# Windowed attention: the values of two items are weighed in one stretch, and moved out together

## The chip, the cores and the metric

The kernel runs on one NeuronCore of one Trainium2 chip. The metric is the device time of one execution in microseconds, and less is better. Instructions are issued to five engines: TensorE (PE in the rows; its weight loads are shown apart as PEld), VectorE (DVE), ScalarE (ACT), GpSimd (POOL) and SyncE (SP, which here only issues DMAs). They meet through semaphores.

## The reference, cut to what matters

One encoder layer over 1024 prompt and 512 sample tokens. A combined projection feeds two attention mixers; an output projection and an expert-choice mixture of experts follow. Only the mixers matter here:

```python
# A) differential attention, 4 heads, two softmax maps each, all keys of the sequence
logits = einsum('bqhmd,bkhmd->bhmqk', q, k) * scale + bias
p = softmax(logits); attn = p[:, :, 0] - lam * p[:, :, 1]
out_a = rmsnorm(einsum('bhqk,bkhe->bqhe', attn, v)) * (1 - lambda_init)
# B) windowed attention, 8 query heads, 2 key/value heads, |i-j| <= 128, sink logit per head
e = exp(logits - m); p = e / (sum(e) + exp(s - m))
out_b = einsum('bngrqk,bnkgd->bnqgrd', p, vb)
```

## The kernel before

All arithmetic is in float32, with the query and key operands of the scores in a split or rounded form. The program has four stages: projections, attention, output projection with router, experts. The change touches attention, which the trace has from about 350 to 650 us.

Attention works through 12 blocks of 128 queries, 8 of the prompt and 4 of the sample. A block has 8 items: four differential ones (DA below; even `k`, one per head) and four windowed ones (WA; odd `k`), of which each covers a pair of heads (m = 0 and 1), one with each of the two value heads. So there are 96 items, 48 of each kind, strictly alternating. `it.nth` numbers the items of one kind from 0 to 47. A DA item has 1024 keys in the prompt and 512 in the sample; a WA item 3 x 128 keys, or 2 x 128 in the first and the last block of a sequence (the edge blocks).

Every engine runs its own software pipeline, written out by hand. At step n TensorE does, in this order: the scores of item n, the transposes of the probabilities of item n-3 (`transpose_probs`), the transpose of the normed output of item n-7 if that is DA (`transpose_output`), and `weigh_values` of item n-4, the product of probabilities and values. So an odd step ends with a transpose of a DA output and then the values of a WA item, and the scores of the next DA item come right behind. ScalarE does at step n: `mix` (item n-7, DA: the transposed output, from PSUM into `mixed`), `mix_window` (item n-5, WA: two copies of 64 partitions x 128 from PSUM into `mixed`), `evacuate_pT` (item n-3: transposed probabilities from PSUM), `square` (item n-5, DA), `exps` (item n). VectorE adds the bias and takes the maximum of item n (two instructions of line 894), after `scale_output` of item n-5, and then combines item n-1. GpSimd adds the two DA maps and norms the DA output.

Three waits matter in the text below. The transposed output lies in PSUM bank 1, which is also a bank of the DA scores (banks 0 and 1 for m = 0), so the scores of a DA item wait for the `mix` of the output that was transposed just before:

```python
if it.differential:
    ge(pe, mixed, it.nth - 3)
```

The exponentials wait for the maxima, and `transpose_output` waits for GpSimd's norm (`o_normed`).

A WA product is a row of float32 matmuls with 64 columns of values as weights, alternating between partitions 0 to 63 (m = 0) and 64 to 127 (m = 1) of bank 7; each float32 matmul is two records in the trace. All other matmuls of the stage use 128 columns of weights.

Of the kernel before, what the change touches and what calls it, by code (L numbers as in the profile page):

```python
# [26 lines left out]
ACT = mybir.ActivationFunctionType  # L27
AX = mybir.AxisListType

P = 128  # L30
D = 1024
# [110 lines left out]
def projections(p):  # L142
# [18 lines left out]
    with ExitStack() as st:  # L161
# [37 lines left out]
        norm1_loaded = sem("norm1_loaded")  # L199
        x_loaded = [sem(f"x_loaded{k}") for k in range(TPC)]  # L200
        slab_loaded = [sem(f"slab_loaded{i}") for i in range(2)]
        ident_zeroed = sem("ident_zeroed")
        ident_ready = sem("ident_ready")
        squared = sem("squared")
        eps_added = sem("eps_added")
        rstd_ready = sem("rstd_ready")
# [51 lines left out]
        with nc.Block() as block:  # L258
# [63 lines left out]

            @block.gpsimd
            def _(pool):
                pool.memset(p.minus_half[:, :], -0.5).then_inc(ident_zeroed, 1)
                pool.memset(p.d_eps[:, :], D * RMS_EPS).then_inc(ident_zeroed, 1)
                pool.memset(p.ident[:, :], 0.0).then_inc(ident_zeroed, 1)
                pool.memset(p.o_eps[:, :], P * SUBLN_EPS).then_inc(ident_zeroed, 1)
                pool.wait_ge(ident_zeroed, 4)
                pool.affine_select(out=p.ident[:, :], in_=p.ident[:, :], compare_op=ALU.not_equal, fill=1.0,  # L330
                                   base=0, pattern=[[-1, P]], channel_multiplier=1).then_inc(ident_ready, 1)

                def rstd(c, k):
                    t = TPC * c + k
# [249 lines left out]
            @block.tensor  # L584
            def _(pe):
                pe.sem_inc(projected, CREDIT)
                pe.wait_ge(ident_ready, 1)

                def make_bias(n):
                    if n == 0:  # L590
# [73 lines left out]
class Item:  # L664
# [3 lines left out]
    def __init__(self, r, k):  # L668
        self.r, self.k = r, k
        self.n = ROUND * r + k  # L670
        self.blk = 2 * r + k // 8
        self.differential = k % 2 == 0
        self.row = k % 8 // 2
        self.slot = self.row % 2
        self.stat = k % 8
        self.nth = (ROUND // 2) * r + k // 2
        self.nth_in_slot = 2 * self.blk + self.row // 2

    def back(self, lag):

# [25 lines left out]
def attention(p):  # L706
    nc, d = p.nc, p.dram
    Q_SLOTS = 4
    with ExitStack() as st:
# [4 lines left out]
        logits_da = p.sb("logits_da", [P, 2, 2, N_PROMPT], stack=st)  # L714
        logits_wa = p.sb("logits_wa", [P, 2, 2, 1 + 3 * P], stack=st)
        pT_da = p.sb("pT_da", [P, 8, P], stack=st)
        pT_wa = p.sb("pT_wa", [P, 6, P], stack=st)
        o_scaled_sb = p.sb("o_scaled_sb", [P, 4, P], stack=st)
        o_squares = p.sb("o_squares", [P, P], stack=st)
        stats = p.sb("stats", [P, 8, 16], stack=st)  # L720
# [25 lines left out]
        o_transposed = sem("o_transposed")  # L746
        mixed = sem("mixed")
        window_scaled = sem("window_scaled")
        window_mixed = sem("window_mixed")

        out_bank = bank(p, 6, P)
        turned_bank = bank(p, 1, P)
        window_out = bank(p, 7, 2 * P)

        def ge(eng, s, value):

# [32 lines left out]
        with nc.Block() as block:  # L789

            @block.sync
            def _(sp):
# [6 lines left out]
                def step(it):  # L799
                    if is_early(it):  # L800
                        if not it.differential:
                            load_window_bias(0)
                        return
                    slot = it.k % Q_SLOTS
                    ge(sp, scores_ready, 2 * (it.n - Q_SLOTS + 1))
                    sp.sem_inc(sp_waits_taken, 1)
                    row = it.row if it.differential else 4 + it.row
                    src = d["q"][row, bass.ds(it.blk, 1)].rearrange("a d n -> (a d) n")
                    for copy in range(2):
                        dst = q_parts[HD * copy:HD * (copy + 1), slot].rearrange("p m a n -> p (m a n)")  # L810
                        sp.dma_start(dst.bitcast(F32), src).then_inc(q_loaded[slot], 16)
                    if not it.differential:
                        if isinstance(it.n, int) and it.n == 3:
                            load_window_bias(1)
                        return
                    k0, width = it.keys()
                    own_blk = it.blk - k0 // P

                    if isinstance(it.n, int) and it.n in PREFETCH_AT:
                        sp.wait_ge(pv_done, PROMPT_ITEMS)  # L820
                        load_w_o(sp, p, PREFETCH_AT[it.n], w_o_unit(p, PREFETCH_AT[it.n]))

# [44 lines left out]
            def _(dve):  # L867
# [35 lines left out]
                                                 ALU.mult, ALU.min).then_inc(negmax_ready, 1)  # L903

                def scale_output(it):
                    dve.wait_ge(pv_done, it.n + 1)
                    dve.wait_ge(recip_ready, 3 * it.nth + 1)
                    ge(dve, o_transposed, it.nth - 1)
                    dve.tensor_scalar(o_scaled_sb[:, it.k % 4, :], out_bank, col(it, "recip"), None, ALU.mult
# [35 lines left out]
            def _(act):  # L945
                def evacuate_pT(it):
                    _, width = it.keys()
                    blocks = width // P // 2 if it.differential else width // P
                    ge(act, pv_done, it.n - 1)
                    for g in range(2):  # L950
                        act.wait_ge(transposed, 2 * it.n + g + 1)
                        dst = pT_da if it.differential else pT_wa
                        act.activation(dst[:, g * blocks:(g + 1) * blocks, :],
                                       bank(p, 4 + g, blocks * P).rearrange("p (b n) -> p b n", n=P), ACT.Copy
                                       ).then_inc(pT_ready, 1)
# [22 lines left out]

                def mix_window(it):

                    act.wait_ge(pv_done, it.n + 1)
                    for m in range(2):
                        half = slice(m * HD, (m + 1) * HD)
                        act.activation(p.mixed[half, 4 + it.row, bass.ds(it.blk * P, P)],
                                       window_out[half, m * P:(m + 1) * P], ACT.Copy).then_inc(window_mixed, 1)

                def step(it):
                    for lag, part in ((7, mix), (5, mix_window), (3, evacuate_pT), (5, square), (0, exps)):
                        o = it.back(lag)
                        if o is None or not exists(o) or (part in (mix, square) and not o.differential) \  # L990
                                or (part is mix_window and o.differential):
                            continue
                        part(o)

# [5 lines left out]
            def _(pe):  # L1000
# [44 lines left out]
                def weigh_values(it):  # L1045
                    k0, width = it.keys()
                    blocks = width // P
                    if it.differential:
                        ge(pe, o_scaled, it.nth)
                        for b in range(blocks):  # L1050
                            if b % (blocks // 2) == 0:
                                pe.wait_ge(pT_ready, 2 * it.n + 1 + b // (blocks // 2))
                            mm = pe.matmul(out_bank, pT_da[:, b, :], p.V[:, k0 // P + b, it.row * P:(it.row + 1) * P],
                                           start=(b == 0), stop=(b == blocks - 1))
                    else:
                        ge(pe, window_mixed, 2 * it.nth)
                        pe.wait_ge(pT_ready, 2 * it.n + 2)
                        v = p.V[:, :, :].rearrange("p t n -> p (t n)")
                        probs = pT_wa[:, 0:2 * blocks, :].rearrange("p (m b) n -> p m b n", m=2)
                        for b in range(blocks):  # L1060
                            at = (k0 + b * P) * (640 // P) + 512
                            for m in range(2):
                                half = slice(m * HD, (m + 1) * HD)
                                mm = pe.matmul(window_out[half, m * P:(m + 1) * P], v[:, at + m * HD:at + (m + 1) * HD],
                                               probs[:, m, b, :], start=(b == 0), stop=(b == blocks - 1))
                    mm.then_inc(pv_done, 1)

                def step(it):
                    for lag, part in ((0, scores), (3, transpose_probs), (7, transpose_output), (4, weigh_values)):
                        o = it.back(lag)  # L1070
                        if o is None or not exists(o) or (part is transpose_output and not o.differential):
                            continue
                        part(o)

# [1234 lines left out]
```

## Time and profile before

| what | value |
|---|---|
| median of 3 runs | 1768.44 us (1767.76 to 1770.37) |
| the profiled execution, its own time | 1769.51 us |
| its span in the trace | 1767.5 us |
| attention in the trace | some 350 to 650 us |
| TensorE busy, share of the span | 97% |
| granted clock of TensorE, mean | 0.989 |

Busy time of TensorE is from modelled ends and matmuls overlap, so a full row doesn't say that the array is at its peak: what tells is the distance from one start to the next. In rows of the timeline an instruction that runs on behind its like is merged with it (xcount), and a start in brackets has what ended the idle time before it.

### The profile page before, as it was taken

The numbers are of one execution on the slowest core, as the hardware profiler recorded it, in microseconds if no ns is written. First come the engines' busy times: TensorE is split into PE (matmuls) and PEld (weight loads), VectorE is DVE, ScalarE is ACT, GpSimd is POOL, SyncE is SP. The second block draws the span as 40 slices with busy tenths as digits, with TensorE's granted clock in tenths as the row PEclk, the third lists the DMA queues.
The fourth block names the chain that finished last, engine by engine and source line by source line (L and its number), as shares of the span: only waits on it lengthen the run. The fifth ranks groups of instructions, "written<-read, shape, count | busy, mean of one in ns | idle before, by whom it ended". The sixth has DMA issues, their size and how long they took to land.

```text
span 1767.5 us, 30770 instructions
## 1 busy us (share of the span) xinstructions
PE 1719.1 (97%) x10838; PEld 1557.7 (88%) x10838; DVE 1190.4 (67%) x2358; ACT 1072.5 (61%) x2140; POOL 389.9 (22%) x552
## 2 busy tenths in 40 slices
PE   9999999899999989999999999999999999999994
PEld 8789898688888878888999999999999999999994
DVE  4442533488888972137777877787777877778776
ACT  4343333389999973332466766666666666666665
POOL 1322402255555542221110011001110011100112
PEclk9999999999999999998999999999999999999997
DMA  7556645655545833334787787877868678677885
GB/s 237 131 165 196 190 126 153 165 162 156 148 152 148 217 109 113 117 113 157 255 274 241 256 268 234 271 242 256 278 221 274 242 266 272 226 261 255 268 269 225
DMA packets 203487, 367.17 MB, mean 208 GB/s; under 512 B 39055, under 2 KB 64655, under 8 KB 202831
## 3 DMA queue, kind: packets, MB, share of 16 engines
q1 hardware_dynamic: 190268, 320.92, 54.3%
q0 software_dynamic: 13120, 44.96, 9.9%
q8 instruction: 58, 0.95, 0.2%
q14 instruction: 41, 0.34, 0.1%
HBM read 321.67 MB, written 50.45 MB: 211 GB/s over the span
## 4 chain that ended last, share of the span: by engine, by line
PE 48%; DVE 2%; DMA 1%; ACT 1%; POOL 1%; issue 0%; DVEq 0%; SPq 0%; ACTq 0%; POOLq 0%
PE psum L2160 21%; PE psum L2162 10%; PE psum L2179 3%; PE psum L2180 3%; PE psum L2181 3%; PE psum L2182 3%; PE psum L2183 3%; PE psum L2145 1%; DMA own_rows<-x 1%; DMA x<-y_s,index 0%; PE psum L93 0%; DVE raw_weights L1860 0%; DVE top_at L1444 0%; DVE affT L1446 0%; DVE weight_parts L1793 0%
## 5 line engine op out<-in xcount | busy, mean ns | idle before, releaser
L2160 PE MATMUL psum<-x_parts,weight_parts 128*128 128x384 f32 x2048 | 583.5, 359 | 1.4 <-DVE x_parts L1838 1.4
L2162 PE MATMUL psum<-x_parts,weight_parts 128*128 128x192 f32 x2048 | 512.7, 250 | 0.0
L1793 DVE TENSOR_TENSOR weight_parts<-raw_weights,weight_parts 128x1024 fp32r<-128x1024 f32 x384 | 451.4, 1220 | 69.3 <-ACT weight_parts L1992 69.3
L1992 ACT ACTIVATE weight_parts<-raw_weights 128x1024 fp32r<-128x1024 f32 x384 | 381.7, 1055 | 23.4 <-DMA raw_weights<-in_w_gate 10.0
L2162 PEld LDWEIGHTS psum<-x_parts,weight_parts 128*128 128x128 f32 x2048 | 391.1, 191 | 0.6
L2160 PEld LDWEIGHTS psum<-x_parts,weight_parts 128*128 128x128 f32 x2048 | 384.2, 188 | 2.2 <-DVE x_parts L1838 1.6
L603 PE MATMUL psum<-x_hi,w_parts 128*128 128x512 f32 x624 | 193.4, 390 | 0.0
L1733 POOL DMA_INDIRECT x<-y_p,index x15 | 24.1, 1609 | 640.7 <-DVE y_s L1855 640.7
L2019 ACT ACTIVATE h_parts<-up_sum 128x192 fp32r<-128x192 f32 x128 | 46.6, 364 | 169.8 <-DVE up_sum L1808 169.6
L603 PEld LDWEIGHTS psum<-x_hi,w_parts 128*128 128x128 f32 x624 | 117.1, 188 | 26.8 <-issue 2.6
L1219 PE MATMUL psum<-w_o_parts,mixed_parts 128*128 128x512 f32 x576 | 137.3, 394 | 0.7 <-DVE w_o_parts L1357 0.7
L842 POOL TENSOR_TENSOR logits_da<-logits_da 128x512 f32<-128x512 f32 (+1 forms) x96 | 103.7, 1102 | 147.9 <-DVE logits_da L928 147.9
L1219 PEld LDWEIGHTS psum<-w_o_parts,mixed_parts 128*128 128x128 f32 x576 | 106.4, 188 | 23.1 <-DVE w_o_parts L1357 1.2
L603 PE MATMUL psum<-x_lo,w_parts 128*128 128x512 f32 x312 | 121.5, 389 | 0.0
L1799 DVE TENSOR_TENSOR gate_sum<-psum,gate_sum 128x192 f32<-128x192 f32 x128 | 45.8, 358 | 100.8 <-ACT gate_sum L1997 100.8
L971 ACT ACTIVATE logits_da<-logits_da,stats 128x1024 f32<-128x1024 f32 (+1 forms) x96 | 95.9, 1003 | 27.4 <-DVE stats L898 27.4
L894 DVE CUSTOM_DVE_ANT_0 logits_da<-psum,bias_da 128x1024 f32<-128x1024 f32 (+1 forms) x94 | 94.4, 1041 | 23.3 <-PE psum L1036 20.3
L418 DVE TENSOR_TENSOR w_parts<-mixed,w_parts 128x2048 fp32r<-128x2048 f32 (+1 forms) x30 | 62.3, 2078 | 66.1 <-ACT w_parts L523 66.1
L371 POOL DMA_DIRECT2D q<-mixed x96 | 59.7, 628 | 194.0 <-DVE mixed L453 193.1
L2179 PE MATMUL psum<-weight_parts,h_parts 128*128 128x512 f32 x256 | 100.9, 394 | 0.7 <-DVE h_parts L1815 0.7
L2181 PE MATMUL psum<-weight_parts,h_parts 128*128 128x512 f32 x256 | 99.7, 389 | 0.0
L2180 PE MATMUL psum<-weight_parts,h_parts 128*128 128x512 f32 x256 | 99.7, 389 | 0.0
(222 smaller groups left out, 3125.0 us busy)
## 6 DMA issues: line engine op xcount, KB each, us to landing
raw_weights<-in_w_gate SPq DMA_DIRECT2D x32, 2048.0 KB, 7.9
raw_weights<-in_w_up SPq DMA_DIRECT2D x32, 2048.0 KB, 8.7
raw_weights<-in_w_down SPq DMA_DIRECT2D x32, 2048.0 KB, 8.8
mixed<-in_w_in SPq DMA_DIRECT2D x96, 256.0 KB, 4.1
q_parts<-q SPq DMA_DIRECT2D x188, 128.0 KB, 3.1
bias_da<-da_rows SPq DMA_DIRECT2D x31, 512.0 KB, 4.3
q<-mixed POOLq DMA_DIRECT2D x96, 128.0 KB, 3.1
mixed<-in_x SPq DMA_DIRECT2D x12, 512.0 KB, 6.0
```

The costliest lines, as they stand in the source:

```text
L603: mm = pe.matmul(out, lhsT(kt), rhs(kt), start=(kt == 0 and i == 0), stop=(kt == KT - 1 and i == len(passes) - 1))
L842: pool.tensor_tensor(logits_da[:, it.slot, 0, cs], logits_da[:, it.slot, 0, cs], logits_da[:, it.slot, 1, cs], ALU.add).then_inc(combined, 1)
L894: dve.tensor_tensor_reduce(out, bank(p, 2 * m, width), bias, 1.0, -3.0e38, ALU.add, ALU.max, col(it, "max", 1, m)).then_inc(logits_ready, 1)
L971: act.activation(out, src, ACT.Exp, bias=col(it, "negmax", 1, m), accum_out=col(it, "sum", 1, m)).then_inc(exp_done, 1)
L1219: mm = pe.matmul(bank(p, 2 * i + c), mixed_parts[:, i, a, j, :], w_parts[:, b, j, c * 512:(c + 1) * 512], start=(j == 0 and k == 0), stop= ...
L1793: dve.tensor_tensor(part_half(u, 1, half), src, part_half(u, 0, half).bitcast(F32), ALU.subtract).then_inc(split, 1)
L1992: act.activation(part_half(u, 0, half), src, ACT.Copy).then_inc(rounded, 1)
L2160: pe.matmul(out.rearrange("p (h n) -> p h n", h=2), w[:, 0, k, cols], x_parts[:, k, :, :], start=(k == 0), stop=False)
L2162: mm = pe.matmul(out[:, 0:SLOTS], w[:, 1, k, cols], x_parts[:, k, 0, :], start=False, stop=(k == KT - 1))
L2179: pe.matmul(down_bank(0, c), h_hi, w_hi[:, n, :], start=first, stop=False)
L2180: pe.matmul(down_bank(0, c), h_hi, w_lo[:, n, :], start=False, stop=False)
L2181: pe.matmul(down_bank(0, c), h_lo, w_hi[:, n, :], start=False, stop=last)
```

## The change

The values of a WA item are no longer weighed at each odd step. At the step of the second item of a pair (`it.slot == 1`) both items are weighed in one stretch, into one whole PSUM bank (`window_out` is now 2 items x 2 halves x 128), and one pair of ScalarE instructions of 64 partitions x 2 x 128 moves both out, where there were two pairs of 64 x 128. The transposed probabilities get a second buffer (`pT_wa` is twice as large). `pv_done` now counts the DA items only, and a new semaphore `window_weighed` counts the WA pairs; the waits are rewritten to match. Elsewhere two semaphores of the projection stage become one (`ident_zeroed`, `ident_ready` into `ident_step`).

```diff
-        pT_wa = p.sb("pT_wa", [P, 6, P], stack=st)
+        pT_wa = p.sb("pT_wa", [P, 2, 6, P], stack=st)
-        window_out = bank(p, 7, 2 * P)
+        window_out = bank(p, 7).rearrange("p (i m n) -> p i m n", i=2, m=2)
 ...
-                        sp.wait_ge(pv_done, PROMPT_ITEMS)
+                        sp.wait_ge(pv_done, PROMPT_ITEMS // 2)
+                        sp.wait_ge(window_weighed, PROMPT_ITEMS // 4)
 ...
                 def evacuate_pT(it):
-                    ge(act, pv_done, it.n - 1)
+                    if it.differential:
+                        ge(act, pv_done, it.nth)
+                    else:
+                        ge(act, window_weighed, it.pair)
 ...
                 def mix_window(it):
-                    act.wait_ge(pv_done, it.n + 1)
+                    act.wait_ge(window_weighed, it.pair + 1)
                     for m in range(2):
                         half = slice(m * HD, (m + 1) * HD)
-                        act.activation(p.mixed[half, 4 + it.row, bass.ds(it.blk * P, P)],
-                                       window_out[half, m * P:(m + 1) * P], ACT.Copy).then_inc(window_mixed, 1)
+                        act.activation(p.mixed[half, 3 + it.row:5 + it.row, bass.ds(it.blk * P, P)],
+                                       window_out[half, :, m, :], ACT.Copy).then_inc(window_mixed, 1)
 ...
-                    else:
-                        ge(pe, window_mixed, 2 * it.nth)
-                        pe.wait_ge(pT_ready, 2 * it.n + 2)
-                        v = p.V[:, :, :].rearrange("p t n -> p (t n)")
-                        probs = pT_wa[:, 0:2 * blocks, :].rearrange("p (m b) n -> p m b n", m=2)
+                        mm.then_inc(pv_done, 1)
+                        return
+
+                    ge(pe, window_mixed, 2 * it.pair)
+                    pe.wait_ge(pT_ready, 2 * it.n + 2)
+                    v = p.V[:, :, :].rearrange("p t n -> p (t n)")
+                    for i in range(2):
+                        probs = pT_wa[:, i, 0:2 * blocks, :].rearrange("p (m b) n -> p m b n", m=2)
                         for b in range(blocks):
                             at = (k0 + b * P) * (640 // P) + 512
                             for m in range(2):
                                 half = slice(m * HD, (m + 1) * HD)
-                                mm = pe.matmul(window_out[half, m * P:(m + 1) * P], v[:, at + m * HD:at + (m + 1) * HD],
+                                mm = pe.matmul(window_out[half, i, m, :], v[:, at + m * HD:at + (m + 1) * HD],
                                                probs[:, m, b, :], start=(b == 0), stop=(b == blocks - 1))
-                    mm.then_inc(pv_done, 1)
+                    mm.then_inc(window_weighed, 1)
 ...
-                        if o is None or not exists(o) or (part is transpose_output and not o.differential):
+                        if o is None or not exists(o) or (part is transpose_output and not o.differential) \
+                                or (part is weigh_values and not o.differential and o.slot == 0):
                             continue
```

On TensorE, two neighbouring pairs of items of a middle block of the prompt stand in the program before as follows (L1043 is `transpose_output`, L1064 the WA values, L1036 scores, L1019 `transpose_probs`, L1053 the DA values):

```order
L1043 MATMUL psum<-ident,o_scaled_sb 128x128
L1064 MATMUL psum<-pT_wa,V 64x128 x6
L1036 MATMUL psum<-kS,q_parts 128x512 x8
L1019 MATMUL psum<-ident,logits_wa 128x128 x6
L1053 MATMUL psum<-V,pT_da 128x128 x8
L1036 MATMUL psum<-wkS,q_parts 128x384 x4
L1019 MATMUL psum<-ident,logits_da 128x128 x8
L1043 MATMUL psum<-ident,o_scaled_sb 128x128
L1064 MATMUL psum<-pT_wa,V 64x128 x6
L1036 MATMUL psum<-kS,q_parts 128x512 x8
```

and in the changed program at the same place (L1048, L1072, L1041, L1024 and L1058 are the same operations):

```order
L1048 MATMUL psum<-ident,o_scaled_sb 128x128
L1041 MATMUL psum<-kS,q_parts 128x512 x8
L1024 MATMUL psum<-ident,logits_wa 128x128 x6
L1058 MATMUL psum<-V,pT_da 128x128 x8
L1041 MATMUL psum<-wkS,q_parts 128x384 x4
L1024 MATMUL psum<-ident,logits_da 128x128 x8
L1048 MATMUL psum<-ident,o_scaled_sb 128x128
L1072 MATMUL psum<-pT_wa,V 64x128 x12
L1041 MATMUL psum<-kS,q_parts 128x512 x8
```

The first six matmuls have moved behind the next output transpose, so that one transpose of an output now has the DA scores right behind it and the next has 12 matmuls between.

On ScalarE the copies out of bank 7 (L984) stood in each pair of items, in a middle block of the prompt:

```order
L971 ACTIVATE logits_wa,stats<-logits_wa,stats 128x385 x2
L984 ACTIVATE mixed<-psum 64x128 x2
L953 ACTIVATE pT_wa<-psum 128x384 x2
L971 ACTIVATE logits_da,stats<-logits_da,stats 128x1024 x2
L976 ACTIVATE mixed<-psum,subg 128x128
L953 ACTIVATE pT_da<-psum 128x512 x2
```

and now (L989) in every second one:

```order
L976 ACTIVATE logits_wa,stats<-logits_wa,stats 128x385 x2
L989 ACTIVATE mixed<-psum 64x2x128 x2
L958 ACTIVATE pT_wa<-psum 128x384 x2
L976 ACTIVATE logits_da,stats<-logits_da,stats 128x1024 x2
L981 ACTIVATE mixed<-psum,subg 128x128
L958 ACTIVATE pT_da<-psum 128x512 x2
L965 ACTIVATE o_squares,stats<-o_scaled_sb 128x128
L976 ACTIVATE logits_wa,stats<-logits_wa,stats 128x385 x2
L958 ACTIVATE pT_wa<-psum 128x384 x2
```

Each has twice the elements; nothing else has moved on this engine.

## Rows read from the trace of the kernel before

**Rows 1.** The page: its span, and engine, busy us, share, instructions.

```profile
span 1767.5 us, 30770 instructions
...
PE 1719.1 (97%) x10838; PEld 1557.7 (88%) x10838; DVE 1190.4 (67%) x2358; ACT 1072.5 (61%) x2140; POOL 389.9 (22%) x552
```

**Rows 2.** Windows: length, busy us of each engine, clock, DMA share, GB/s.

```profile
384.00:537.00 153.00, 153.00 (x1210) 136.14 (x1209) 133.98 (x395) 140.05 (x375) 83.87 (x110) 1.00 0.51 152
...
592.00:627.50 35.50, 34.60 (x276) 28.89 (x274) 33.45 (x129) 35.16 (x122) 19.32 (x36) 1.00 0.77 198
```

**Rows 3.** Waits, 384 to 537 us: who for whom, us, times, longest.

```profile
ACT logits_da L971 <- DVE stats L898: 11.9, 22, 0.5
PEld psum L1064 <- issue: 3.7, 22, 0.2
PEld psum L1036 <- ACT mixed L976: 1.9, 11, 0.2
```

**Rows 4.** Timeline, a middle block of the prompt: start us, us, instruction.

```profile
439.80 0.27 PE L1043 MATMUL psum<-ident,o_scaled_sb 128*128 128x128 f32 x1
...
446.07 1.13 ACT L971 ACTIVATE logits_da<-logits_da,stats 128x1024 f32<-128x1024 f32 x1
...
446.78 0.27 PE L1043 MATMUL psum<-ident,o_scaled_sb 128*128 128x128 f32 x1
...
446.99 0.88 PE L1064 MATMUL psum<-pT_wa,V 128*64 128x128 f32 x12
...
447.20 0.35 ACT L976 ACTIVATE mixed<-psum,subg 128x128 f32<-128x128 f32 x1
...
447.79 2.11 PE L1036 MATMUL psum<-kS,q_parts 128*128 128x512 f32 x8
...
449.28 1.23 DVE L894 CUSTOM_DVE_ANT_0 logits_da<-psum,bias_da 128x1024 f32<-128x1024 f32 x1 [0.69 <-PE psum L1036]
...
451.90 1.15 ACT L971 ACTIVATE logits_da<-logits_da,stats 128x1024 f32<-128x1024 f32 x1 [0.55 <-DVE stats L898]
```

**Rows 5.** Instructions on `pT_wa`, 384 to 537 us: duration min/median/max, starts.

```profile
L1064 PE MATMUL psum<-pT_wa,V x264: 272/273/324, 384.2 to 531.3; 128*64 128x128 f32 x132
```

**Rows 6.** Timeline, the passage from the prompt's last block to the sample's first.

```profile
557.65 0.66 PE L1064 MATMUL psum<-pT_wa,V 128*64 128x128 f32 x8
...
558.32 0.35 ACT L976 ACTIVATE mixed<-psum,subg 128x128 f32<-128x128 f32 x1
...
558.72 1.20 PE L1036 MATMUL psum<-kS,q_parts 128*128 128x512 f32 x4 [0.40 <-ACT mixed L976]
...
568.94 0.66 PE L1064 MATMUL psum<-pT_wa,V 128*64 128x128 f32 x8
569.53 1.20 PE L1036 MATMUL psum<-kS,q_parts 128*128 128x512 f32 x4
```

**Rows 7.** Timeline at the end of attention: ScalarE waits for the output transpose.

```profile
644.26 0.33 PE L1043 MATMUL psum<-ident,o_scaled_sb 128*128 128x128 f32 x1
...
644.62 0.37 ACT L976 ACTIVATE mixed<-psum,subg 128x128 f32<-128x128 f32 x1 [0.67 <-PE psum L1043]
```

**Rows 8.** Timeline, a middle block of the sample.

```profile
607.75 0.88 PE L1064 MATMUL psum<-pT_wa,V 128*64 128x128 f32 x12
...
609.03 0.49 DVE L928 TENSOR_SCALAR logits_da<-logits_da,stats 128x512 f32<-128x512 f32 x1
...
609.60 0.69 DVE L894 CUSTOM_DVE_ANT_0 logits_da<-psum,bias_da 128x512 f32<-128x512 f32 x1
...
610.15 0.56 ACT L984 ACTIVATE mixed<-psum 64x128 f32<-64x128 f32 x2
...
612.09 0.40 POOL L853 TENSOR_TENSOR o_scaled_sb<-o_scaled_sb,stats 128x128 f32<-128x128 f32 x1
...
612.54 0.14 PEld L1043 LDWEIGHTS psum<-ident,o_scaled_sb 128*128 128x128 f32 x1 [0.34 <-POOL o_scaled_sb L853]
...
612.80 0.88 PE L1064 MATMUL psum<-pT_wa,V 128*64 128x128 f32 x12
```

More of the change, by code:

```diff
@@ L201, in projections @@
         slab_loaded = [sem(f"slab_loaded{i}") for i in range(2)]
-        ident_zeroed = sem("ident_zeroed")
-        ident_ready = sem("ident_ready")
+        ident_step = sem("ident_step")
         squared = sem("squared")
@@ L324, in _ @@
             def _(pool):
[L325 to L329, printed above, removed]
+                pool.memset(p.minus_half[:, :], -0.5).then_inc(ident_step, 1)
+                pool.memset(p.d_eps[:, :], D * RMS_EPS).then_inc(ident_step, 1)
+                pool.memset(p.ident[:, :], 0.0).then_inc(ident_step, 1)
+                pool.memset(p.o_eps[:, :], P * SUBLN_EPS).then_inc(ident_step, 1)
+                pool.wait_ge(ident_step, 4)
                 pool.affine_select(out=p.ident[:, :], in_=p.ident[:, :], compare_op=ALU.not_equal, fill=1.0,
-                                   base=0, pattern=[[-1, P]], channel_multiplier=1).then_inc(ident_ready, 1)
+                                   base=0, pattern=[[-1, P]], channel_multiplier=1).then_inc(ident_step, 1)
                 def rstd(c, k):
@@ L586, in _ @@
                 pe.sem_inc(projected, CREDIT)
-                pe.wait_ge(ident_ready, 1)
+                pe.wait_ge(ident_step, 5)
                 def make_bias(n):
@@ L677, in __init__ @@
         self.nth_in_slot = 2 * self.blk + self.row // 2
+        self.pair = (ROUND // 4) * r + k // 4
     def back(self, lag):
@@ L748, in attention @@
         window_scaled = sem("window_scaled")
+        window_weighed = sem("window_weighed")
         window_mixed = sem("window_mixed")
@@ L905, in scale_output @@
                 def scale_output(it):
-                    dve.wait_ge(pv_done, it.n + 1)
+                    dve.wait_ge(pv_done, it.nth + 1)
                     dve.wait_ge(recip_ready, 3 * it.nth + 1)
@@ L948, in evacuate_pT @@
                     blocks = width // P // 2 if it.differential else width // P
-                    ge(act, pv_done, it.n - 1)
+                    if it.differential:
+                        ge(act, pv_done, it.nth)
+                    else:
+                        ge(act, window_weighed, it.pair)
                     for g in range(2):
                         act.wait_ge(transposed, 2 * it.n + g + 1)
-                        dst = pT_da if it.differential else pT_wa
+                        dst = pT_da if it.differential else pT_wa[:, it.slot]
                         act.activation(dst[:, g * blocks:(g + 1) * blocks, :],
@@ L990, in step @@
                         if o is None or not exists(o) or (part in (mix, square) and not o.differential) \
-                                or (part is mix_window and o.differential):
+                                or (part is mix_window and (o.differential or o.slot == 0)):
                             continue
```

## The prediction

> **What bounds the kernel now.** The page comes first: TensorE is busy for 97% of the span [rows 1], so the question is whether the change shortens or lengthens TensorE's path. Only attention is touched, and the windows say how full its engines are there. In the middle blocks of the prompt TensorE shows 153.00 of 153 us, ScalarE 140.05 (92%) and VectorE 133.98 (88%), at full clock; in the sample's middle blocks ScalarE shows 35.16 of 35.5 us (99%), VectorE 33.45 and TensorE 34.60 [rows 2]. So several engines are near their limit at once, and the sum has to go by the chain from one engine to the next, which the timeline gives.
>
> Take a middle block of the prompt. One DA and one WA item together take 446.78 - 439.80 = 6.98 us, from one output transpose to the next [rows 4]. Behind a transpose stand the 12 records of the WA values at 446.99, and behind them the DA scores at 447.79. These scores also wait for the `mix` on ScalarE of the output that was transposed just before. That `mix` starts at 447.20, where the exponentials (446.07 + 1.13) end, and ends at 447.55. What does a late `mix` look like? In a late block the WA product ends early and TensorE is idle for 0.40 until ScalarE is done [rows 6]. In the middle blocks it is only the weight loads that show 0.17 of idle time, the same 0.2 at most whether the row names `mix` (11 times) or "issue" (11 times) [rows 3]. So there `mix` is not late. But it is nearly so: 447.55 against 447.79 leaves 0.24, and where `mix` is the one that decides, the scores follow 0.05 behind its end (558.32 + 0.35 = 558.67, scores at 558.72) [rows 6]. So the slack is 0.19.
>
> The second path runs in a circle: scores at 447.79, the maxima on VectorE at 449.28, which had been idle for 0.69 waiting for them, the exponentials at 451.90, after 0.55 idle, waiting for the maxima, then `mix`, then the next scores [rows 4]. The wait of ScalarE is there in all 22 pairs of this stretch [rows 3]. This circle takes 6.98 - 0.19 = 6.79 us. The reader should see the two limits side by side: TensorE's own row of work 6.98, the circle 6.79, both through the same point, the start of the DA scores.
>
> **The change part by part.** TensorE's number of matmuls is the same. What changes is that every second DA output transpose (call this the light step) has the scores directly behind it, and the other (the heavy step) has 24 records where there were 12.
>
> *Heavy step.* The 12 records span 0.88, 8 records 0.66 [rows 4, 6]: 0.22 for 4 more, 0.055 each. Twelve more cost 0.66, eight more (edge blocks) 0.44. They stand between the transpose and the scores, where in a middle block TensorE has nothing to spare, so scores, maxima, exponentials and next `mix` all come 0.66 later. Queued behind them is everything on TensorE, and VectorE and ScalarE wait in the circle.
>
> *Light step.* TensorE would be ready for the scores right behind the transpose (446.78 + 0.27 at the latest), but it waits for `mix`, whose start is set by the exponentials in front of it on ScalarE: the scores can start at 447.60 rather than 447.79. It gives back 0.19, not the 0.80 from 446.99 to 447.79 that has been taken out. A second bound says about the same: where ScalarE is free, `mix` starts 0.36 behind the start of the transpose and takes 0.37 [rows 7], so 0.78 with the 0.05, against 1.01 now (447.79 - 446.78): at most 0.23. I take 0.19.
>
> So two pairs cost 0.66 - 0.19 = 0.47 more. The stretch has 264 records of WA values, 12 to a block of them, so 22 WA items and 11 pairs of them [rows 5]: 11 x 0.47 = **5.2 us**.
>
> *Edge blocks and the passage to the sample.* Here a heavy step costs between nothing and its full price. At 557.65 the records end (last start 557.65 + 0.66 - 0.27 = 558.04) 0.68 before the scores at 558.72; 0.2 of it is the usual distance, so 0.48 covers the 0.44 of eight more records: cost 0. At 568.94 the same sum gives 569.33 and scores at 569.53, no cover: cost 0.44 [rows 6]. Seven heavy steps are of this kind (items 1, 3, 27, 29, 31, 33 and 35 of the WA items). At the middle of the two ends, 0.22 each: **1.5 us**, from 0 to 3.1. The last two (45 and 47) lie in the tail, where TensorE waits for GpSimd's norm; I cost them at nothing. If that cover were gone they would be 0.9.
>
> *Middle blocks of the sample.* A pair takes 612.80 - 607.75 = 5.05 us [rows 8]. VectorE has no gap over 0.08 (609.03 + 0.49 = 609.52 against 609.60), and the transpose waits 0.34 for GpSimd's norm, which hangs on VectorE's instruction at 609.03 through GpSimd's queue. From that instruction's end, 609.52, to the transpose at 612.54 are 3.02, so 0.66 more in the product behind it reach the next maxima in full. The light step could give back 1.06 - 0.78 = 0.28 on TensorE (the distance transpose to scores is 0.26 + 0.80), but VectorE's full row gives only 0.08, and that is used up by the gap. ScalarE is relieved: two copies cost 0.56 for each item [rows 8], and two of twice the size perhaps 0.72 for two, an estimate between 0.56 and 1.12; that is 0.4 less in two pairs. It helps only if ScalarE is what holds the others, and VectorE, at 94%, stands right behind it. Bounds: 0.38 (full return) and 0.66; I take 0.6, near the full price, because of VectorE. Four heavy steps (37, 39, 41, 43): **2.4 us**.
>
> *The rest* costs nothing. The moved `mix_window` waits for a product of 0.88 + 0.66 = 1.54 us, and on ScalarE its turn comes 610.15 - 607.75 = 2.40 us behind the product's start, even where ScalarE is full [rows 8]. If it did wait, the prompt's idle 0.55 on ScalarE would take it up. The second `pT_wa` buffer makes the evacuation wait for the pair before, which is weighed a step earlier as now. The wait ahead of SP's `w_o` loads falls at the same step. The merged semaphores of the projections add no wait.
>
> Sum: 5.2 + 1.5 + 2.4 = 9.1 us. On the profiled execution, 1769.51 (span 1767.5, about 2 outside it), that is 1778.6; on the median of the runs, 1.1 lower, **1777.5 us**. The clock is full at 1.00 in these windows [rows 2], and the idle time of the light step (447.60 - 447.05, 0.55 us) is about as long as the idle 0.40 of the edge blocks, so I change nothing for it.
>
> **Rivals.** *A: the change of the array's shape is what costs (faster, 1761).* The WA values use 64 columns, everything else 128, and around them stand 0.21 (446.78 to 446.99) and 0.19 (447.60 to 447.79) instead of the normal distance between matmuls [rows 4]. The change has half as many such passages: 24 x 0.25 to 24 x 0.40 is 6 to 9.6 us. For it speaks that these distances are there in all 22 pairs [rows 3]. It decides if the scores of a light step don't have to wait for `mix`, that is if `mix` ended before 447.1; it ended at 447.55. So what is saved turns into a wait.
>
> The Trainium skill states the rule, in TensorEngine Tiling (Array Packing), Key Properties: a change of the tiling mode drains TensorE. By that rule the trace agrees, with 0.2 us at both sides, and counting passages alone would give rival A's 6 to 9.6 us of gain where the chain of rows gives 9 of loss.
>
> *B: ScalarE holds everything (no change, 1768).* 0.4 us less for two pairs is 0.4 x 24 = 9.6 us, which would cancel my sum. It needs ScalarE without idle time in the prompt, where it waits 22 times for VectorE, 11.9 us in all [rows 3]; only the sample's ScalarE is full.
>
> *C: the light step gives nothing back (slower, 1784).* If `mix` came later in it than now, each heavy step would cost in full: 24 x 0.66 = 15.8 us. Against it: the exponentials ahead of `mix` are bound to the scores and move with them.
>
> **Chances.** My forecast 0.78 with its own range 1773 to 1781 (edges 0 to 3.1, sample 1.5 to 2.6, light step's return 0.1 to 0.23), A 0.07, B 0.09, C 0.06. A measurement of this kernel tells about 0.2%, 3.5 us, from no change. Slower: forecast and C, 0.84. Same: B and a bit, 0.09. Faster: 0.07. The range takes in my own and part of B and C: 1770.5 to 1782.
>
> **What the profile after would show.** In the prompt's middle blocks the distance between output transposes alternates: about 6.79 (or a little less) and 7.64 instead of 6.98 twice. In the light step TensorE is idle about 0.55, released by `mix`; in the heavy one the WA values show x24 in 1.54 us, and VectorE's idle time ahead of the DA maxima grows from 0.69 to about 1.35. Attention is 9 us longer, nothing else changes. I am wrong if the light step takes under 6.4 us, if the 24 records take less than 1.4 us, or if the transposes after heavy steps come early enough that the next pair makes up the delay.

## The result, and the profile after

The changed kernel takes 1777.67 us (median of 5, 1776.92 to 1779.41) against 1767.76 us (median of 5) for the one before beside it. The ratio is 1.0054, with a 95% interval of 1.0043 to 1.0066: it is slower, by 9.9 us between the medians. The forecast was 1777.5, that is 9.1 us more.

The window of the stretch that answers to 384 to 537 us of the kernel before comes first (length, busy us of PE, PEld, DVE, ACT, POOL, clock, DMA share, GB/s):

```profile
384.00:541.00 157.00, 150.83 (x1200) 135.45 (x1200) 131.75 (x392) 136.61 (x351) 79.96 (x110) 1.00 0.48 147
```

TensorE had no idle time there before [rows 2], and now 6 us of it. All other engines are busy for a smaller share as well. When everybody idles more in the same work, look for who waits for whom (384 to 541 us; us in total, times, longest):

```profile
DVE logits_da L896 <- PE psum L1041: 20.2, 22, 1.3
ACT logits_da L976 <- DVE stats L900: 15.3, 22, 0.7
PEld psum L1041 <- ACT mixed L981: 8.8, 11, 0.8
PE psum L1041 <- ACT mixed L981: 6.2, 11, 0.6
ACT pT_wa L958 <- PE psum L1024: 3.4, 11, 0.6
PEld psum L1041 <- issue: 1.9, 11, 0.2
PEld psum L1072 <- issue: 1.8, 11, 0.2
```

In the kernel before, the first of these rows was, from 384 to 537 us:

```profile
DVE logits_da L894 <- PE psum L1036: 15.1, 22, 0.7
```

Two rows are new in kind and not only in number. TensorE itself (PE, not only its weight loads) waits 11 times, 0.56 us each, for the `mix` on ScalarE: once for each light step of these 22 pairs of a DA and a WA item. The other 11 times the scores follow the values with the usual 0.2. And ScalarE waits 11 times, 0.31 each, for the transposed probabilities of a WA item (L1024), which TensorE now delivers late behind a heavy step. The timeline of the changed kernel, two pairs in the middle of the prompt, has both kinds of step:

```profile
441.44 0.27 PE L1048 MATMUL psum<-ident,o_scaled_sb 128*128 128x128 f32 x1
442.28 2.11 PE L1041 MATMUL psum<-kS,q_parts 128*128 128x512 f32 x8 [0.56 <-ACT mixed L981]
...
448.23 0.27 PE L1048 MATMUL psum<-ident,o_scaled_sb 128*128 128x128 f32 x1
448.44 1.53 PE L1072 MATMUL psum<-pT_wa,V 128*64 128x128 f32 x24
449.90 2.11 PE L1041 MATMUL psum<-kS,q_parts 128*128 128x512 f32 x8
...
455.86 0.27 PE L1048 MATMUL psum<-ident,o_scaled_sb 128*128 128x128 f32 x1
```

From transpose to transpose the pair with the light step takes 448.23 - 441.44 = 6.79 us, the one with the heavy step 455.86 - 448.23 = 7.63. Before, both took 6.98 [rows 4]. Two pairs are 14.42 instead of 13.95, 0.47 more (0.46 by the mean of the 11 in the table below). In the light step the scores come 0.84 behind the transpose instead of 1.01; in the heavy one 1.67.

ScalarE got what the change promises it: the merged copies take 0.375 us each (second row: total us, mean ns), 0.78 for two items from the start of the first to the end of the second, instead of 0.56 for each item [rows 8]:

```profile
451.37 0.78 ACT L989 ACTIVATE mixed<-psum 64x256 f32<-64x256 f32 x2
...
L989 ACT ACTIVATE mixed<-psum 64x256 f32<-64x256 f32 x48 | 18.0, 375 | 1.6 <-PE psum L1072 1.0
```

It is simply idle for longer: its wait for the maxima is 15.3 us instead of 11.9 [rows 3].

For the whole stage I use one measure, worked out in each trace from the starts of the 48 output transposes: 1 to 4 are the prompt's first edge, 4 to 26 its middle, 26 to 36 the passage over the edge blocks into the sample, 36 to 44 the sample's middle, 44 to 48 the tail, and then comes the distance to the first matmul of the output projection. The profiled kernels side by side, in us, one profiled execution of each, with the median of their runs:

| kernel | 1-4 | 4-26 | 26-36 | 36-44 | 44-48 | to output | median |
|---|---|---|---|---|---|---|---|
| before | 20.88 | 153.26 | 55.12 | 39.53 | 14.80 | 6.46 | 1767.76 |
| the change | 21.08 | 158.32 | 56.87 | 41.51 | 15.52 | 5.32 | 1777.67 |
| `own_step` | 20.88 | 153.26 | 55.31 | 39.57 | 14.73 | 5.31 | 1768.01 |
| `four_copies` | 21.08 | 158.34 | 56.83 | 41.58 | 15.40 | 5.31 | 1779.42 |
| `change_bank3` | 20.39 | 149.52 | 55.55 | 41.96 | 14.87 | 5.32 | 1765.16 |
| `before_bank3` | 19.85 | 153.26 | 54.67 | 39.31 | 14.74 | 6.49 | 1766.74 |
| `light_pad` | 21.08 | 158.35 | 56.85 | 41.64 | 14.89 | 5.32 | 1776.39 |
| `hybrid_bank3` | 20.41 | 149.44 | 55.04 | 39.57 | 14.75 | 6.30 | 1763.61 |
| `own_bank3` | 19.90 | 153.26 | 54.80 | 39.55 | 14.75 | 5.32 | 1766.79 |
| `values_first` | 22.09 | 168.15 | 58.90 | 43.94 | 15.73 | 6.35 | 1794.01 |

The kernel before ran again beside the experiments: 1768.42 us (27 runs) beside the first four, 1767.72 (21 runs) beside the last four.

### The profile page after: what moved, and what is told of

The parts are those of the page before. It is cut to its first block, busy times and chain, and to the rows that moved or that the text cites. A ratio compares the mean times of both kernels' runs of the same rounds, so it can differ in the third digit from the quotient of the medians.

```text
span 1775.9 us, 30702 instructions
## 1 busy us (share of the span) xinstructions
PE 1716.6 (97%) x10838; PEld 1560.1 (88%) x10838; DVE 1187.8 (67%) x2358; ACT 1069.1 (60%) x2092; POOL 389.6 (22%) x552
## 4 chain that ended last, share of the span: by engine, by line
PE 48%; DVE 2%; DMA 1%; ACT 1%; POOL 1%; issue 0%; DVEq 0%; SPq 0%; ACTq 0%; POOLq 0%
PE psum L2169 21%; PE psum L2171 10%; PE psum L2188 3%; PE psum L2189 3%; PE psum L2190 3%; PE psum L2191 3%; PE psum L2192 3%; PE psum L2154 1%; DMA own_rows<-x 1%; PE psum L93 0%; DMA x<-y_s,index 0%; DVE raw_weights L1869 0%; DVE top_at L1453 0%; DVE affT L1455 0%; DVE weight_parts L1802 0%
## 5 line engine op out<-in xcount | busy, mean ns | idle before, releaser
L896 DVE CUSTOM_DVE_ANT_0 logits_da<-psum,bias_da 128x1024 f32<-128x1024 f32 (+1 forms) x94 | 94.3, 1040 | 32.6 <-PE psum L1041 30.4
L1041 PE MATMUL psum<-kS,q_parts 128*128 128x512 f32 x320 | 88.9, 417 | 17.4 <-ACT mixed L981 12.8
L2188 PE MATMUL psum<-weight_parts,h_parts 128*128 128x512 f32 x256 | 100.9, 394 | 1.0 <-DVE h_parts L1824 1.0
L2190 PE MATMUL psum<-weight_parts,h_parts 128*128 128x512 f32 x256 | 99.7, 389 | 0.0
```

Source lines behind the costliest of these rows:

```text
L896: dve.tensor_tensor_reduce(out, bank(p, 2 * m, width), bias, 1.0, -3.0e38, ALU.add, ALU.max, col(it, "max", 1, m)).then_inc(logits_ready, 1)
L1041: mm = pe.matmul(bank(p, 2 * m + c // 512, w), q_parts[:, slot, m, part, :], k_src, start=(part == 0), stop=(part == 1))
L2188: pe.matmul(down_bank(0, c), h_hi, w_hi[:, n, :], start=first, stop=False)
L2190: pe.matmul(down_bank(0, c), h_lo, w_hi[:, n, :], start=False, stop=last)
```

## The experiments

Theory: the loss is one of place. The 24 records of the heavy step stand between an output transpose and the DA scores, where TensorE has nothing to spare, and the place that they leave empty in the light step becomes a wait for the `mix`. Rivals: the merged ScalarE copies or their wait cost the time; or TensorE's light step is slow for a reason of its own. The first two runs take the change apart.

**`own_step`: the merged copies alone.**

```diff
-                    for i in range(2):
+                    for i in (it.slot,):
 ...
-                    mm.then_inc(window_weighed, 1)
+                    if it.slot == 1:
+                        mm.then_inc(window_weighed, 1)
 ...
-                        if o is None or not exists(o) or (part is transpose_output and not o.differential) \
-                                or (part is weigh_values and not o.differential and o.slot == 0):
+                        if o is None or not exists(o) or (part is transpose_output and not o.differential):
```

> The change without its first half: each WA item is weighed at its own step again (12 records behind every output transpose, two probability buffers and one shared bank as in the change), and only the move out is merged, two ScalarE instructions of 64 x 256 for two items. Chain theory (the loss is the 24 records standing between an output transpose and the DA scores): the prompt's pairs are back at 6.98 us each, the loss is gone, 1765.5 to 1768.5 us; ScalarE's relief shows only in the sample, at most 2 us. Rival (the merged copies or their wait cost the time): stays near 1777.

Measured: 1768.01 us, ratio 1.0001 (0.9991 to 1.0010). The middle of the prompt is back at 153.26 to the hundredth. The sample's middle is 39.57 against 39.53: ScalarE's relief of 0.34 us for two items shows nowhere, not even where ScalarE was busy for 99% [rows 2]. A full row of an engine doesn't say that others wait for it.

**`four_copies`: the one stretch alone.**

```diff
-                        act.activation(p.mixed[half, 3 + it.row:5 + it.row, bass.ds(it.blk * P, P)],
-                                       window_out[half, :, m, :], ACT.Copy).then_inc(window_mixed, 1)
+                        for i in range(2):
+                            act.activation(p.mixed[half, 3 + it.row + i, bass.ds(it.blk * P, P)],
+                                           window_out[half, i, m, :], ACT.Copy).then_inc(window_mixed, 1)
 ...
-                    ge(pe, window_mixed, 2 * it.pair)
+                    ge(pe, window_mixed, 4 * it.pair)
```

> The change without its second half: both WA items in one stretch of 24 records, but moved out by four ScalarE instructions of 64 x 128, as many as before. Chain theory: the prompt's steps stay 6.79 and 7.62 us, the sample gets up to 2 us worse because ScalarE is full there: 1777.5 to 1780 us. Rival (the loss comes from the merged copies): back to 1768.

Measured: 1779.42 us, ratio 1.0058 (1.0045 to 1.0072). All of the loss is here. The extra 2 us in the sample that I allowed for are not: 41.58 against 41.51 of the change. So the two halves of the change cost 0 and some 10 us (by their ratios), and the merged copies are acquitted, and with them the second buffer, the shared bank and the merged semaphores, which `own_step` has too.

**`change_bank3`: the wait for the `mix` moved.** The transposed output goes to bank 3, which only the last two matmuls of the prompt's DA scores write. TensorE's work stays the same.

```diff
-        turned_bank = bank(p, 1, P)
+        turned_bank = bank(p, 3, P)
 ...
-                    if it.differential:
-                        ge(pe, mixed, it.nth - 3)
 ...
+                            if it.differential and m == 1 and c == 512:
+                                ge(pe, mixed, it.nth - 3)
```

> The change, with the transposed DA output in bank 3 instead of bank 1, so that only the last two of the eight matmuls of the DA scores of the prompt wait for the copy of it, and none in the sample. Chain theory: the light step's wait of 0.56 us is gone, and two prompt pairs take what TensorE has to issue, 13.95 less one passage between column widths of 0.25 to 0.35, so 13.6 to 13.7 us against 14.41: 11 x 0.75 = 8 us less than the change, some more in the edge blocks, 1763 to 1768 us. Passage rival (A of the prediction): with the wait away the saved passages show, below 1766. If ScalarE or VectorE bound the light step instead, nothing moves: 1777.

Measured: 1765.16 us, ratio 0.9987 (0.9978 to 0.9996). The middle of the prompt falls from 158.32 to 149.52 us, 0.80 for each two pairs, and is now shorter than in the kernel before. The first four waits of this kernel in that stretch are these; no row of TensorE waiting for the `mix` is left, here or below them:

```profile
POOL logits_da L844 <- DVE logits_da L930: 64.1, 22, 3.5
ACT logits_da L976 <- DVE stats L900: 12.2, 22, 0.7
DVE logits_da L896 <- PE psum L1041: 10.6, 11, 1.0
PEld psum L1041 <- issue: 1.9, 11, 0.2
```

So in the prompt's middle it was that wait, and nothing else of that size, that held the light step. The sample's middle doesn't gain (41.96): there the wait for the `mix` isn't what keeps the light step from paying back. Its timeline names what is. In all light steps of the sample's middle the scores now wait for VectorE's maxima of the WA item before (L896; the DA scores go into the banks from which it reads), and in all heavy ones the output transpose waits for GpSimd's norm:

```profile
600.15 0.27 PE L1048 MATMUL psum<-ident,o_scaled_sb 128*128 128x128 f32 x1
600.97 1.16 PE L1041 MATMUL psum<-kS,q_parts 128*128 128x512 f32 x4 [0.55 <-DVE stats L896]
...
605.39 0.33 PE L1048 MATMUL psum<-ident,o_scaled_sb 128*128 128x128 f32 x1 [0.58 <-POOL o_scaled_sb L855]
```

**`before_bank3`: the same edit on the kernel before.** It tells whether the gain is that of a better bank for any kernel.

> The kernel before with the same move to bank 3. Chain theory: the middle blocks of the prompt have 0.19 us of slack at this wait and stay at 6.98 us; only the edge blocks, where the scores wait 0.2 to 0.5 us for the copy, gain: about 2 us, 1765 to 1767 us. If the wait were what bounds the middle blocks as well, 22 x 0.2 us more: below 1762.

Measured: 1766.74 us, ratio 0.9992 (0.9983 to 1.0001). The prompt's middle stays at 153.26, as the slack of 0.19 said it would; the edges give back 1.03 and 0.45. Together with the run before: in the kernel before TensorE's own row of work is the limit of the prompt's middle; in the change it is the wait in each light step, and TensorE's work in each heavy one.

**`light_pad`: work put into the light step's hole.**

```diff
+                    o = it.back(4)
+                    if o is not None and exists(o) and not o.differential and o.slot == 0:
+                        ge(pe, window_mixed, 2 * o.pair)
+                        keep_busy(pe, p, 7, 2)
```

> The change, with two more 128-column float32 matmuls of the identity (four records, some 0.45 us) in every light step, right behind the output transpose; their result is overwritten. Chain theory: they lie inside the 0.56 us that TensorE waits for the copy there, so the 24 x 0.45 = 10.8 us of added work cost nothing: 1776.5 to 1778.5 us. If the light step's idle time is not a wait for the copy but something that TensorE's own work pushes, up to 1788.

Measured: 1776.39 us, ratio 1.0045 (1.0031 to 1.0059), not slower than the change, and the middle of the prompt 158.35 against 158.32. Its timeline shows the added matmuls (L93) inside the hole, and the scores still 0.84 behind the transpose:

```profile
455.54 0.27 PE L1048 MATMUL psum<-ident,o_scaled_sb 128*128 128x128 f32 x1
455.65 0.61 PE L93 MATMUL psum<-ident 128*128 128x128 f32 x4
456.38 2.11 PE L1041 MATMUL psum<-kS,q_parts 128*128 128x512 f32 x8
```

Four records, 0.11 us each from start to start, in 24 light steps are some 10 us of extra matmul work, and they are free, where 0.66 us more in a heavy step of the prompt's middle cost their full length.

**`values_first`: the same instructions at another place.** Own steps, but the values stand ahead of the output transpose.

```diff
-                    for lag, part in ((0, scores), (3, transpose_probs), (7, transpose_output), (4, weigh_values)):
+                    for lag, part in ((0, scores), (3, transpose_probs), (4, weigh_values), (7, transpose_output)):
```

> Own steps and merged copies, but the WA values stand ahead of the output transpose instead of behind it. The same instructions, no cover for the copy of the transposed output: transpose to scores takes 0.77 us at least, with 0.80 of values in front. Chain theory: a prompt pair takes 5.97 + 0.80 + 0.77 = 7.5 instead of 6.98, 22 x 0.55 = 12 us in the middle of the prompt and some more in the sample: 1778 to 1788 us. If place doesn't matter and only TensorE's amount of work does: 1768.

Measured: 1794.01 us, ratio 1.0144 (1.0129 to 1.0160), above the range that I gave. The direction is right and the size too small: a prompt pair takes 7.64 us (168.15 / 22) and not 7.5, and against `own_step` the edges and the sample's middle lose another 1.2 + 3.6 + 4.4 = 9.2, where I had said "some". The timeline shows what it is:

```profile
453.08 1.03 PE L1024 MATMUL psum<-ident,logits_da 128*128 128x128 f32 x8
454.05 0.88 PE L1072 MATMUL psum<-pT_wa,V 128*64 128x128 f32 x12
454.85 0.33 PE L1048 MATMUL psum<-ident,o_scaled_sb 128*128 128x128 f32 x1
455.64 0.73 PE L1041 MATMUL psum<-kS,q_parts 128*128 128x512 f32 x2 [0.46 <-ACT mixed L981]
```

From transpose to scores are 0.79, near the 0.77 costed. That is the way out of the array, over ScalarE and back, and nothing stands in it. From values to transpose are 0.80, as costed too. What was missing in the 7.5 is the way into the values: they start 0.21 behind the last transpose of probabilities (453.08 + 1.03 - 0.27 = 453.84), where in the kernel before the output transpose followed it in 0.11. So in the kernel before, most of what a WA item costs TensorE was covered: its values lay inside those 0.79 us, and without that cover each pair is 0.68 us longer (168.15 against 153.26 us for the 22).

**`hybrid_bank3`: one stretch where it pays.** As `change_bank3`, but in the sample each item is weighed at its own step.

```diff
-                    for i in range(2):
+                    for i in (range(2) if it.r < PROMPT_ROUNDS else (it.slot,)):
 ...
-                    mm.then_inc(window_weighed, 1)
+                    if it.slot == 1:
+                        mm.then_inc(window_weighed, 1)
 ...
-                                or (part is weigh_values and not o.differential and o.slot == 0):
+                                or (part is weigh_values and not o.differential and o.slot == 0
+                                    and o.r < PROMPT_ROUNDS):
```

> WA values in one stretch for two items in the prompt, at each item's own step in the sample, moved out together in both, and the transposed output in bank 3. Chain theory: the prompt's middle takes 149.5 us as in the run of the change with bank 3, the sample's middle some 39.4 us instead of 42.0: 1761 to 1764 us. If the sample's loss comes from the merged copies or the shared bank instead of the 24 records, it stays at 42 and the time at 1765.

Measured: 1763.61 us, ratio 0.9974 (0.9965 to 0.9983), the best of the series. The sample's middle is back at 39.57, with merged copies and shared bank still in place, so its loss came from the 24 records too. A light and a heavy step in the prompt's middle:

```profile
451.90 0.27 PE L1048 MATMUL psum<-ident,o_scaled_sb 128*128 128x128 f32 x1
451.93 2.10 PE L1041 MATMUL psum<-kS,q_parts 128*128 128x512 f32 x8
...
457.88 0.27 PE L1048 MATMUL psum<-ident,o_scaled_sb 128*128 128x128 f32 x1
458.08 1.53 PE L1072 MATMUL psum<-pT_wa,V 128*64 128x128 f32 x24
459.54 2.11 PE L1041 MATMUL psum<-kS,q_parts 128*128 128x512 f32 x8
```

In its light step the scores start 0.03 behind the transpose, in the heavy one the values 0.20.

**`own_bank3`: the same without the one stretch.** The sum of the two edits that are harmless or good by themselves.

> Every WA item weighed at its own step, moved out by the merged copies, the transposed output in bank 3: the kernel before with bank 3 and merged copies. Chain theory: the prompt's middle stays at 153.3 us (bounded by what TensorE issues, with a passage for each item), so 1764.5 to 1767 us, and the difference of 2 to 4 us to the hybrid is what the saved passages between column widths are worth (11 x 0.34 in the middle).

Measured: 1766.79 us, ratio 0.9992 (0.9983 to 1.0002). The prompt's middle is 153.26 again. The hybrid takes 149.44 there: (153.26 - 149.44) / 11 = 0.35 us for each WA pair weighed together. Between the medians are 3.2 us; the two intervals just touch, the traces are 3.8 us apart in this stretch.

## Why the prediction was right

*The sum.* It held in total (9.1 forecast, 9.9 between the medians) and in its largest term, for the reason that it gave. That 1777.5 is within 0.2 of 1777.67 is luck: the kernel before ran at 1767.76 beside it, 0.7 below the 1768.44 that the forecast started from. By the table, the change less before:

| term | forecast | measured |
|---|---|---|
| middle of the prompt | 5.2 | 5.06 |
| edge blocks and passage | 1.5 (0 to 3.1) | 0.20 + 1.75 = 1.95 |
| middle of the sample | 2.4 (1.5 to 2.6) | 1.98 |
| tail, to the output projection | 0 | 0.72 - 1.14 = -0.42 |

These make 8.6 us. What lies in front of them is 0.4 shorter (first output transpose at 362.71 instead of 363.11 us), the stages behind 0.2 longer, which gives the 8.4 us between the two spans (1775.9 and 1767.5). The medians are 9.9 apart; from the lowest to the highest of five executions are 3.4 us before and 2.5 after.

*Heavy step, 0.66.* Right: 24 records span 1.53 against 0.88, 0.65 more, and the pair takes 7.63 instead of 6.98. Behind it VectorE waits 1.33 for the scores, where the prediction had 1.35, and in the light step 0.51:

```profile
443.77 1.23 DVE L896 CUSTOM_DVE_ANT_0 logits_da<-psum,bias_da 128x1024 f32<-128x1024 f32 x1 [0.51 <-PE psum L1041]
...
451.39 1.23 DVE L896 CUSTOM_DVE_ANT_0 logits_da<-psum,bias_da 128x1024 f32<-128x1024 f32 x1 [1.33 <-PE psum L1041]
```

*Light step, 0.19.* Right: 6.79, and the 0.56 idle with `mix` as releaser is the row that I had named. `change_bank3` and `light_pad` show that it is a wait and not work: with the wait moved it goes, and filled with work it costs nothing.

*The edge blocks.* The 1.5 is the middle of two ends, which no row decided, so only its range was a forecast. One item was counted wrong: WA item 27 lies in the last middle block of the prompt and has 12 records, not 8; its heavy step cost 0.59, near the 0.66 of the middle and not the 0.22 that it was given. Where the prediction saw cover (item 29) the heavy step cost 0.01, as it said. But the light steps, which it put at nothing here, make up 0.8 of the 1.95, 0.51 of it in one; no run takes that apart.

*The middle of the sample.* The total is right (0.50 for each heavy step, 0.6 forecast), and that the merged copies don't help there is shown by `own_step` and `four_copies`. The split is not as forecast, so part of the hit is luck: from transpose to transpose the four heavy steps cost 0.17 to 0.40 and not 0.66, and the four light ones give nothing back but cost 0.01 to 0.32. The reason, VectorE, was argued from its row without gaps. The changed kernel's timeline adds that VectorE waits 1.02 us for the scores behind a heavy step, and is gapless again in the pair with the light one:

```profile
605.32 0.49 DVE L930 TENSOR_SCALAR logits_da<-logits_da,stats 128x512 f32<-128x512 f32 x1
...
606.83 0.69 DVE L896 CUSTOM_DVE_ANT_0 logits_da<-psum,bias_da 128x512 f32<-128x512 f32 x1 [1.02 <-PE psum L1041]
...
611.09 0.49 DVE L930 TENSOR_SCALAR logits_da<-logits_da,stats 128x512 f32<-128x512 f32 x1
...
611.49 0.68 DVE L896 CUSTOM_DVE_ANT_0 logits_da<-psum,bias_da 128x512 f32<-128x512 f32 x1
```

`change_bank3` rules out the `mix` as what alone holds the light step there, and its timeline has VectorE's maxima as releaser in its place, 0.5 to 0.65 us each time. No run shortens VectorE or GpSimd, so how much each would give back is open.

*The tail* was costed at nothing. Its two heavy steps are worth some 0.15 us (44-48 in `change_bank3` and `light_pad`: 14.87 and 14.89, against 14.73 and 14.75 in `own_step` and `own_bank3`); the -0.42 comes from the clock, which the prediction left alone. This is in the last section.

*Rival A*, the passages between column widths, was right in its price, and its condition, that the scores of a light step don't have to wait, was not met. `hybrid_bank3` against `own_bank3` gives 0.35 us for each pair weighed together, inside the 0.25 to 0.40 of the prediction. It takes the move of the transposed output to another bank to collect it; without that the light step's wait eats it. That the price lies in the change of width, and not in the semaphores waited for on the way, is told by the timelines: behind the same output transpose the next matmul starts 0.20 later if it is one of the values, with 64 columns of weights, and 0.03 later if it is one of the scores, with 128 (`hybrid_bank3`), and from values to scores it is 0.20 in `own_bank3` too, where the wait for the `mix` no longer stands between them. By the rule of the Trainium skill in TensorEngine Tiling (Array Packing), Key Properties, that a change of the tiling mode drains TensorE, the trace agrees once nothing else holds the step; that the 0.2 us are such a drain, and not something else about the narrow weights, no run here separates. *Rival B*, ScalarE as the bound, falls by `own_step`: 24 x 0.34 = 8 us less of ScalarE's work, ratio 1.0001. *Rival C*, no return from the light step, falls by the 6.79 us in the prompt; in the sample's middle the light steps do give nothing back.

## What to carry to other kernels

Before two pieces of work are merged, ask what the second piece was hiding at its old place: here the products filled the 0.8 us that a transposed tile needs to leave the array, be copied and free its bank, and merged they filled one such hole twice and left the next one empty. A saving on the engine that sets the pace is real only if the wait that it lays open is shorter than what was there, so look for the row just behind the removed work and what else it waits for. Then see whether the wait can be moved; here another bank, written later, was enough for the saving to come (0.35 us for each pair weighed together).

## What the runs showed that was not expected

The passage out of attention takes 6.46 us before and 5.32 after, though both do the same there. It is TensorE's clock. The kernel before, behind its last output transpose, for which TensorE had been idle for 1.53 us (windows as above: the granted clock, as a share of 2.4 GHz, stands behind the last count in brackets, here 0.58), and its dummy matmuls:

```profile
646.70:649.00 2.30, 2.29 (x11) 2.01 (x11) 0.00 (x0) 0.37 (x1) 0.00 (x0) 0.58 0.00 0
...
646.87 2.14 PE L93 MATMUL psum<-ident 128*128 128x128 f32 x10
```

and the changed kernel:

```profile
650.00:656.00 6.00, 4.55 (x32) 3.75 (x30) 0.35 (x1) 2.90 (x11) 2.28 (x6) 0.72 0.01 3
656.00:658.00 2.00, 1.69 (x13) 1.53 (x14) 0.00 (x0) 1.01 (x3) 0.00 (x0) 1.00 0.00 0
...
653.82 1.74 PE L1072 MATMUL psum<-pT_wa,V 128*64 128x128 f32 x16
...
656.18 1.28 PE L93 MATMUL psum<-ident 128*128 128x128 f32 x10
```

In the last blocks of attention TensorE idles between pieces of work, and in both kernels the clock falls from 2.4 to 1.2 GHz there for a while. In the kernel before it is low for the ten dummy records, 2.14 us instead of 1.28. In the changed one it had fallen earlier (0.50 from 652 to 654 us) and hit the last values, 1.74 for 16 records that span 1.10 at the full clock (0.88 for 12, 0.22 for four more), and was back up for the dummies.

It doesn't fall everywhere. `own_step` has 1.00 over the whole of this stretch, with TensorE idle for over a fifth of it:

```profile
640.00:652.00 12.00, 9.43 (x76) 7.86 (x76) 3.61 (x4) 7.93 (x18) 2.67 (x7) 1.00 0.27 69
```

and so have `own_bank3`, `change_bank3` and `light_pad`. These four have the short tail and the short passage (14.73 to 14.89 and 5.31 or 5.32). The clock is low in the tail of the change and of `four_copies` (15.52 and 15.40), and in the passage of the kernel before, `before_bank3`, `hybrid_bank3` and `values_first` (6.30 to 6.49). So the clock is worth some 0.6 or 1.1 us here, or nothing. Each kernel was profiled once, so whether the place is a matter of the edit or changes from one execution to the next is not shown, nor what decides it: single microseconds between two kernels of this program say nothing unless the stages are looked at one by one.
